# New transfer order and routing for the weights and embeddings of an encoder block, and four gate blocks formed during the LayerNorm

### Which function is being tuned?

```python
h = rms_norm(x, norm1_g)
z = einsum("bsd,dk->bsk", h, w_in)          # 1024 -> 3584: a, gate, pool, two gates of 1024
gates = sigmoid(z[..., c3:] + b_gate)
y_conv = conformer_conv(z[..., :c1], z[..., c1:c2], ...)   # GLU, depthwise conv 31, LayerNorm, silu, 512 -> 1024
y_pool = multiscale_pool(z[..., c2:c3], w_pool, pool_scale)
x = x + einsum("bsd,de->bse", gates[..., :D] * y_conv + gates[..., D:] * y_pool, w_out)
x = x + expert_choice_ffn(rms_norm(x, norm2_g), ...)       # 16 experts, 256 tokens each per sequence
g = sigmoid(rms_norm(x, norm3_g) @ w_ple_gate + b_ple_gate)
e = rms_norm(p @ w_ple, ple_norm_g)                        # p: 256 per token
x = rms_norm(x + g * e, final_g)
```

### Which lines change?

The inputs are laid out by the host so that each partition reads long runs: w_in in 28 column chunks in the order of use, and the other weights and p (now already transposed) by partition. The activations' first tiles are requested first; small constants wait until they are needed. The four chunks of w_in have semaphores of their own. The gate weights, the branch weights, the output weights and the conversions of expert weights are each issued behind one V read-back (v2). p is converted to bf16 by one transfer in memory, in the second sequence, and loaded whole before the routing. The routing steps then hold two matmuls of an embedding each, and further embeddings lie in its later waits. Four gate blocks, not one, are formed during the LayerNorm, in bank pairs 2/3 and 4/5. The casts of expert 1's first two matrices come before the gathers, and the staged loads of the expert after a converted one are requested before the converted one's own.

```diff
+CHUNKS = [c + i for i in range(4) for c in (4, 0, 8)] + list(range(12, 28))
 # sp_program
-        e.dma_start(out=colpack[:], in_=colpack_d).then_inc(sem["su"], 16)
-        e.dma_start(out=g2b[:], in_=gains[1, :].partition_broadcast(128)).then_inc(sem["su"], 16)
...
         for n in range(4):
             load_a(n)
+        e.dma_start(out=colpack[:], in_=colpack_d).then_inc(sem["su"], 16)
...
+        e.wait_ge(sem["ptc"], 16)
+        e.dma_start(out=pTall[:], in_=PTS).then_inc(sem["ept"], 16)
...
+        def load_w(ex, c12):
+            m, c = c12 // 4, c12 % 4
+            ch = 12 * ndirect(ex) + c12
+            if ch >= NST:
+                e.wait_ge(sem["wc"], ch - NST + 1)
+            e.dma_start(out=stage[ch % NST][:], in_=W32[m][ex, c * 256:(c + 1) * 256, :].rearrange("(k p) f -> p k f", p=128)).then_inc(sem["wl%d" % (ch % NST)], 16)
...
             if ex in CONV:
+                for c12 in range(NST):
+                    load_w(ex + 1, c12)
...
+            for c12 in range(NST if ex - 1 in CONV else 0, 12):
+                load_w(ex, c12)
 # pool_program
-        for c0 in (512, 0, 1024):
-            e.dma_start(out=WA[:, :, c0:c0 + 128], in_=w_in[:, c0:c0 + 128].rearrange("(k p) c -> p k c", p=128)).then_inc(sem["wk0"], 16)
+        def load_chunk(i):
+
+            e.dma_start(out=WA[:, 3 * i:3 * i + 3, :, :].rearrange("p j k c -> p j (k c)"),
+                        in_=w_in[3 * i:3 * i + 3, :, :].rearrange("j p f -> p j f")).then_inc(sem["wk%d" % i], 16)
+
+        def load_gates(q):
+
+            e.dma_start(out=WA[:, 12 + 4 * q:16 + 4 * q, :, :].rearrange("p j k c -> p j (k c)"),
+                        in_=w_in[12 + 4 * q:16 + 4 * q, :, :].rearrange("j p f -> p j f")).then_inc(sem["wgt"], 16)
...
+                if n == 7:
+                    load_chunk(1)
+                if n == 11:
+                    e.dma_start(out=TAPS, in_=taps_d).then_inc(sem["w48c"], 16)
+                if n == 15:
+                    load_chunk(2)
+                    load_chunk(3)
...
             if s == 0:
-                e.wait_ge(sem["v"], 4)
-                for k in range(8):
-                    e.dma_start(out=WA[:, k, 1536:3584], in_=w_in[k * 128:(k + 1) * 128, 1536:3584]).then_inc(sem["wgt"], 16)
...
+                for i in range(4):
+                    e.wait_ge(sem["v2"], 16 * (i + 1))
+                    if i < 2:
+                        load_gates(2 * i)
+                        load_gates(2 * i + 1)
+                    elif i == 2:
+                        e.dma_start(out=Wco[:].rearrange("p k c -> p (k c)"), in_=w_co).then_inc(sem["wrest"], 16)
+                        e.dma_start(out=Wpool[:].rearrange("p g c -> p (g c)"), in_=w_pool).then_inc(sem["wrest"], 16)
+                    else:
+                        e.dma_start(out=Wout[:].rearrange("p k c -> p (k c)"), in_=w_out).then_inc(sem["wol"], 16)
+                        for pos in range(3):
+                            convert(pos)
...
+            else:
+                for i in range(4):
+                    e.wait_ge(sem["v2"], 16 * (4 + i + 1))
+                    convert(6 + i)
...
+                e.dma_start(out=PTS, in_=p_in, max_dma_last_dim=2048).then_inc(sem["ptc"], 16)
+                for pos in range(10, 12):
+                    convert(pos)
...
-                if s == 0 and n % 2 == 0 and n < 10:
-                    convert(n // 2)
-                if s == 1 and n % 2 == 0 and n < 30:
-                    convert(n // 2)
+                if s == 0 and n < 6 and n % 2 == 0:
+                    convert(3 + n // 2)
+                if s == 1 and n < 21 and n % 2 == 0:
+                    convert(12 + (n - 16) // 2)
...
+        for c in range(8):
+            cast(1, c)
+        e.wait_ge(sem["hx"], 32)
+        e.wait_ge(sem["idx"], 1)
+        gather(0)
+        gather(1)
 # pe_program
+                bank = 4 if b == 0 and j % 2 == 1 else 2
+                back = 2 if b == 0 else 1
+                if J % 32 >= back:
+                    e.wait_ge(sem["gsa"], 2 * (J - back) + 1)
+                mm8(bank, 12 + j, b).then_inc(sem["gp"], 1)
...
             gate_products(0, 0)
+            gate_products(0, 1)
             for g in range(4):
...
+                if g % 2 == 1:
+                    gate_products(0, 2 + g // 2)
...
-                    if b + j > 0:
+                    if b >= 1:
                         gate_products(b, j)
                     branch_products(b, j)
+                    if b == 0 and 1 <= j < 5:
+                        gate_products(0, j + 3)
...
-                r = None
-                for q in range(2):
-                    r = e.transpose(out=psb(7)[:, q * 128:(q + 1) * 128], in_=pbc[k % 2][:, q * 128:(q + 1) * 128], identity=ident_bf[:])
-                r.then_inc(sem["etr"], 1)
...
         for k in range(NSTEP):
             e.wait_ge(sem["rb"], k + 1)
             e.matmul(psf(4)[:, 0:1], lhsT=sameq[:], rhs=cntT[:], start=True, stop=True).then_inc(sem["rn"], 1)
-            embed(k)
-        embed(NSTEP)
+            if k >= 4:
+                i = (k - 4) // 2
+                embed(i, k % 2, 2 * (i % 2), i - 1)
...
+        for i in range(26, 32):
+            for h in range(2):
+                embed(i, h, 2 if i % 2 == 0 else 6, i - 1 if i >= 27 else 0)
```

More of the change, by code:

```diff
@@ L234, in build @@
     candT, baseT, tmpT, cntT, needT = [rm.take(n, [128, 1], F32) for n in ("candT", "baseT", "tmpT", "cntT", "needT")]
[L237 to L242, removed]
+    pTall = at(88, "pTall", [128, 32 * 256], BF16)
+    Wple0 = rm.take("Wple0", [128, 2, D], BF16)
+    ejunk = rm.take("ejunk", [128, D], BF16)
     fw = Bump(nc, base, 8 * K, 56 * K)
@@ L361, in sp_program @@
                 continue
[L362 to L367, removed]
+            for c12 in range(NST if ex - 1 in CONV else 0, 12):
+                load_w(ex, c12)
         def load_f(i):
             e.dma_start(out=x2[i % NF][:, 0:D], in_=ACC[i * 128:(i + 1) * 128, :]).then_inc(sem["xld%d" % (i % NF)], 16)
-            e.dma_start(out=pT[i % NF][:], in_=PTS[i]).then_inc(sem["xld%d" % (i % NF)], 16)
-        e.wait_ge(sem["h2s0"], 16 * 16 + 16 * 16)
-        e.wait_ge(sem["h2s1"], 16 * 16 + 16 * 16)
+            e.dma_start(out=pT[i % NF][:], in_=PTS[:, i * 256:(i + 1) * 256]).then_inc(sem["xld%d" % (i % NF)], 16)
         e.wait_ge(sem["dn"], 8 * (NE - 1))
@@ new lines, in pool_program @@
+                if n == 7:
[5 more added lines that the diff above has]
+                    load_chunk(3)
+            for bb in range(4):
+                pool_block(s, 0, bb)
+            if s == 0:
+                for i in range(4):
[10 more added lines that the diff above has]
+                            convert(pos)
+                    if 1 <= i < 3:
@@ L525, in pool_program @@
                         for bb in range(4):
                             pool_block(s, i, bb)
+            else:
+                for i in range(4):
+                    e.wait_ge(sem["v2"], 16 * (4 + i + 1))
+                    convert(6 + i)
+                    if 1 <= i < 3:
+                        for bb in range(4):
+                            pool_block(s, i, bb)
+                e.dma_start(out=PTS, in_=p_in, max_dma_last_dim=2048).then_inc(sem["ptc"], 16)
+                for pos in range(10, 12):
+                    convert(pos)
@@ L558, in gather @@
                                      in_offset=bass.IndirectOffsetOnAxis(ap=idxT[:, q % 2, c:c + 1], axis=0)).then_inc(sem["xg%d" % sl], 16)
-        for k in range(2):
-            e.dma_start(out=Wple0[:, k, :], in_=w_ple[k * 128:(k + 1) * 128, :]).then_inc(sem["epw"], 16)
+        e.dma_start(out=Wple0[:].rearrange("p k f -> p (k f)"), in_=w_ple).then_inc(sem["epw"], 16)
         e.dma_start(out=lower[:], in_=lower_d).then_inc(sem["rtl"], 16)
@@ L578, in pool_program @@
                 gather(ex + 1)
-            if ex + 1 < NE:
+            if ex >= 1 and ex + 1 < NE:
                 for c in range(8):
@@ L595, in pool_program @@
                 e.wait_ge(sem["dn"], 8 * (NE - 1))
[L596 to L599, removed]
+                e.dma_start(out=Wpg[:].rearrange("p k f -> p (k f)"), in_=w_pg).then_inc(sem["wf"], 16)
+                e.dma_start(out=Wple[:].rearrange("p k f -> p (k f)"), in_=w_ple).then_inc(sem["wf"], 16)
         for k in range(4):
@@ L649, in transposes_a, with mm8 @@
             r.then_inc(sem["tr"], 1)
-        def mm8(bank, W, c0, b):
+        def mm8(bank, j, b):
             r = None
             for k in range(8):
-                r = e.matmul(psf(bank), lhsT=W[:, k, c0:c0 + 128], rhs=hT[:, k, b * 512:(b + 1) * 512], start=(k == 0), stop=(k == 7))
+                r = e.matmul(psf(bank), lhsT=WA[:, j, k, :], rhs=hT[:, k, b * 512:(b + 1) * 512], start=(k == 0), stop=(k == 7))
             return r
@@ L844, in pe_program, with embed, embed_pair @@
         barrier(e, 1)
-        def embed(k):
-            if k < 32:
-                e.wait_ge(sem["ec"], k + 1)
```

(65 more changed lines are left out.)

179 lines of the change are left out of this document (65 added, 114 removed), and 4 rows, old and new, of the table OP_SEMS.

### Where does the old version spend its time?

One profiled execution on the slowest core, in us unless ns is written; L12 is line 12 of the kernel. 1 busy time (PEld: TensorE's weight loads), 2 busy tenths in 40 slices (PEclk: granted clock), 3 DMA queues, 4 the chain that ended last, 5 costly groups with the idle time before them and its releaser, 6 DMA issues.

```text
span 2105.0 us, 26902 instructions; the slowest of 8 cores (2053.5 to 2105.0 us)
## 1 busy us (share of the span) xinstructions
PE 1695.2 (81%) x8794; PEld 809.3 (38%) x8794; DVE 791.0 (38%) x1146; ACT 625.1 (30%) x968; POOL 757.9 (36%) x705
## 2 busy tenths in 40 slices
PE   1856799957868999235549999979988999958997
PEld 0423344434434444123224444434434444423333
DVE  2536544544374544133352222212211111225776
ACT  2301433244123333134332222212211111216665
POOL 2465411022662111031124354464553662712332
PEclk9978799989988999655569999989998888989999
DMA  9482159973741899885129999999999999974553
GB/s 200 99 147 48 41 100 156 158 218 114 117 75 41 151 163 165 162 254 174 31 62 256 247 288 271 277 281 279 285 281 266 270 286 259 246 139 150 185 180 131
DMA packets 175863, 381.76 MB, mean 181 GB/s; under 512 B 36048, under 2 KB 84048, under 8 KB 175696
## 3 DMA queue, kind: packets, MB, share of 16 engines
q1 hardware_dynamic: 108000, 276.60, 42.3%
q0 software_dynamic: 58512, 97.14, 30.5%
q10 hardware_dynamic: 9216, 6.30, 1.1%
HBM read 344.21 MB, written 114.29 MB: 218 GB/s over the span
## 4 chain that ended last, share of the span: by engine, by line
PE 51%; DMA 28%; issue 6%; DVE 5%; POOL 4%; ACT 3%; SPq 2%; ACTq 0%; POOLq 0%; DVEq 0%
PE ps L654 12%; PE ps L960 7%; DMA acc_scr<-xtC 6%; PE ps L938 6%; PE ps L943 6%; PE ps L987 6%; DMA stage<-w_exp_gate 4%; PE ps L795 3%; DMA stage<-w_exp_down 2%; DMA stage<-w_exp_up 2%; DMA xg<-h_scr,idxT 2%; DMA V<-v_scr 2%; PE ps L776 2%; DMA pt_scr<-pTs 2%; PE ps L865 2%
## 5 line engine op out<-in xcount | busy, mean ns | idle before, releaser
L654 PE MATMUL ps<-hT,WA 128*128 128x512 bf16 x1792 | 421.0, 390 | 24.0 <-DVE hT L1243 9.2
L411 POOL CAST we<-stage 128x2048 bf16<-128x2048 f32 x132 | 261.2, 1984 | 195.7 <-DMA stage<-w_exp_gate 98.6
L654 PEld LDWEIGHTS ps<-hT,WA 128*128 128x128 bf16 x1792 | 176.2, 100 | 234.4 <-issue 48.7
L938 PE MATMUL ps<-xgT,we 128*128 128x512 bf16 x1024 | 252.8, 392 | 1.1 <-DVE xgT L1550 1.1
L943 PE MATMUL ps<-xgT,we 128*128 128x512 bf16 x1024 | 251.6, 390 | 0.0
L960 PE MATMUL ps<-we,hidT 128*128 128x512 bf16 x1024 | 244.4, 398 | 4.1 <-DVE hidT L1559 3.5
L1559 DVE TENSOR_TENSOR hidT<-ps,sge 128x512 bf16<-128x512 f32 x128 | 88.5, 692 | 373.9 <-PE ps L943 373.9
L424 POOL TENSOR_SCALAR st<-st 128x1 f32<-128x1 f32 x64 | 14.2, 222 | 485.6 <-ACT h2t L1043 411.0
L1181 ACT ACTIVATE sge<-ps 128x512 f32<-128x512 f32 x128 | 76.4, 597 | 378.6 <-PE ps L938 370.0
L592 POOL DMA_INDIRECT acc_scr<-ye,idxT x64 | 101.2, 1581 | 214.9 <-DVE ye L1566 174.2
L938 PEld LDWEIGHTS ps<-xgT,we 128*128 128x128 bf16 x1024 | 102.5, 100 | 129.7 <-issue 32.7
(11 more groups left out here) (200 smaller groups left out, 2135.5 us busy)
## 6 DMA issues: line engine op xcount, KB each, us to landing
stage<-w_exp_gate SPq DMA_DIRECT2D x44, 1024.0 KB
stage<-w_exp_up SPq DMA_DIRECT2D x44, 1024.0 KB
stage<-w_exp_down SPq DMA_DIRECT2D x44, 1024.0 KB
we<-w SPq DMA_DIRECT2D x15, 2048.0 KB, 33.9
xtA<-x SPq DMA_DIRECT2D x32, 512.0 KB, 10.2
xtC<-x SPq DMA_DIRECT2D x32, 512.0 KB, 6.6
acc_scr<-xtC SPq DMA_DIRECT2D x32, 512.0 KB, 11.4
x<-acc_scr SPq DMA_DIRECT2D x32, 512.0 KB, 3.5
```

What stands on the lines that cost most here:

```text
L411: e.tensor_copy(out=WE[ex % 2][c // 4][:, 2 * (c % 4):2 * (c % 4) + 2, :], in_=stage[ch % NST][:]).then_inc(sem["wc"], 1)
L654: r = e.matmul(psf(bank), lhsT=W[:, k, c0:c0 + 128], rhs=hT[:, k, b * 512:(b + 1) * 512], start=(k == 0), stop=(k == 7))
L938: r = e.matmul(psf(2 + f % 2), lhsT=Wg[:, k, f * 128:(f + 1) * 128], rhs=xgT[sl][:, k, :], start=(k == 0), stop=(k == 7))
```

### How fast was the old version?

| | before |
|---|---|
| median of 3 runs | 2093.0 us |
| profiled execution | 2106.98 us, span of the slowest core 2105.0 us |
| spans of the 8 cores | 2053.5 to 2105.0 us |
| granted clock of the 8 cores | 0.877 to 0.897 |
| TensorE busy | 1695.2 us (81%) |
| VectorE, ScalarE, GpSimd busy | 791.0, 625.1, 757.9 us |
| DMA | 381.76 MB, mean 181 GB/s |
| chain that ended last | PE 51%, DMA 28%, issue 6%, DVE 5%, POOL 4%, ACT 3% |

### What was predicted before the run?

Where the change acts, the prediction took the kernel to be bound by waits on transfers and short dependent chains. Its terms summed to 165 us, from 2093 to 1928 us; the forecast was 1930 us, range 1870 to 1995 us.

### Faster or slower?

Change in run time: -4.1%.

| | before | after |
|---|---|---|
| median of the runs | 2093.0 us | 2004.38 us (4 runs, 1999.12 to 2014.48) |
| ratio to before | | 0.9591, 95% interval 0.9525 to 0.9657 |
| profiled execution, span of the slowest core | 2106.98 us, 2105.0 us | 2014.48 us, 2012.7 us |
| spans of the 8 cores | 2053.5 to 2105.0 us | 1973.1 to 2012.7 us |
| granted clock of the 8 cores | 0.877 to 0.897 | 0.903 to 0.918 |

The change takes 4.1% off, about half of the 163 us forecast.

What follows compares the result with a forecast made beforehand.

Steps and rivals of the forecast that it cites:

- The start: Start of the kernel, where the first weights' transfer stands on the chain until 43.6 us: start near 30 us, 20 us less.
- The first sequence's V: First sequence: read-backs of scratch copy V cost TensorE 25.9 us; with gate weights starting after it, 25 us less.
- The second sequence's V and hb: Second sequence: waits on V (13.2 us) and hb (14.8 us), beside conversions now later or fewer: 20 us less.
- Gate blocks in the LayerNorm: Three more gate blocks move into each LayerNorm, where TensorE is partly idle: 12 us per sequence, 24 us less.
- The end of the second merge: End of the second sequence: 35.1 us wait for h2T, with three conversions remaining there instead of seven: 25 us less.
- Routing: 32 routing steps lose most of a transpose and round trip, about 1.3 us each: 42 us less, moved embeddings returning 6.
- Experts: Expert stretch: experts with late gathers (35.7 us) start with eight more chunks ready: 15 us less, bytes unchanged.
- The forecast's way to the other side: Gate weights and conversions hit later V read-backs or experts, clock falls: about 2060 us (within 2%, chance 0.05); new stall 2140.

### Why was the prediction wrong?

The direction was right and so was the largest part; the size was not: 163 us less were forecast (1930 us), 4.1% came (2004.38 us, outside 1870 to 1995 us). The main cause of the measured gain is p, transposed beforehand and converted in one transfer, which takes the transposes and round trips out of the 32 counting steps. With the old embedding code put back alone, the kernel took 2058.21 us against 2013.2 and 2019.18 us of two other variants on the same chip that kept the prepared p, and the stretch from the first step to the first expert product 195.8 us instead of 149.2 us (150.0 and 152.4 us in those two variants). This stretch gave 45.3 of the 88.4 us that the stretches gave in all.

The step that failed most is the second sequence's mixing: 20 us less were forecast from its waits on V and hb, and it took 20.7 us more, 41 of the 77 us by which the forecast sum (165 us) exceeds the sum of the stretches (88.4 us). The step overlooked that a transfer moved behind a wait delays the computing that stands behind it on the same engine.

- **The start, 20 us less.** Right, and larger: the first projection starts at 25.0 us instead of 50.0 us, the median of eight cores. Nothing of it was tried alone.
- **The first sequence's V, 25 us less.** The wait fell as forecast but not to nothing, from 25.9 to 9.9 us on the slowest cores, and the step fell at what it left out: the stretch gave 9.2 us, as a new wait on upad, the buffer that ScalarE fills and GpSimd's window means read, took 8.6 us there. GpSimd runs its instructions in order, and the change put the transfers' wait for V's read-back ahead of the window means that free upad. I read that move in the diff as one of transfers only. With the window means ahead again, the stretch fell by a further 12.0 us, both kernels timed on one chip. That the later start of the gate weights shortened the wait on V was not tried alone.
- **The second sequence's V and hb, 20 us less.** Wrong: the stretch grew by 20.7 us. Its V wait stayed (11.0 to 19.5 us, before 11.4 to 19.7 us), and so did the wait on hb (14.8 us before, 16.1 us after, from 400 to 640 us on the slowest cores). 17.3 us of upad wait came on top (16.3 to 20.2 us on the eight cores of a second profile). With the window means ahead the median stretch fell from 168.2 to 150.7 us, about what it was before the change (150.0 us); so the upad wait is nearly the whole loss. With four conversions moved from beside V to behind the LayerNorm, the V wait was 3.9 to 6.9 us on seven of eight cores, which shows that these conversions hold V up.
- **Gate blocks in the LayerNorm, 24 us less.** Mis-sized: with one block instead of four, the first sequence's LayerNorm was 2.3 us shorter and its merge 4 to 6.5 us longer, so three more blocks are worth 2 to 4 us there; in the second sequence nothing could be told. I had counted 12 us per sequence, more than the 10.4 us that three blocks take by the forecast's own price of 3.45 us each, which is the matmuls' time at full clock. Where the rest of these 10.4 us went was not shown; the slow clock on some cores is a part.
- **The end of the second merge, 25 us less.** Right in kind, 14.3 us in size. The 35.1 us from which the 25 us were taken were those of the slowest core, and 15.7 us of them lay inside the merge; behind the merge the eight cores waited 10.6 to 20.6 us, and 6.2 us after the change. The merges themselves gave 6.8 and 10.8 us that I had not counted apart from the gates.
- **Routing, 36 us less.** Right in its mechanism: 42.0 us in the steps, as forecast, and 3.3 us more behind them, where I had given 6 us away. That the 42 us came out to the figure is partly luck: VectorE's small update in each step became slower and took 11.3 us more on the slowest cores, which the forecast did not have.
- **Experts, 15 us less.** Wrong: 7.5 us more. The forecast said itself that this stretch keeps its bytes, and yet gave it 15 us for eight early chunks. From 1200 to 1600 us the transfers' share is 1.00 to 1.02 on the slowest core. With the early casts, the early gathers and the new load order undone, the first expert product came 11.7 us later, counted from the first step, and the expert stretch was 9.3 us shorter, on cores 4 to 7 against the same four of a variant on the same chip that kept them (the one with one gate block). From the first step to the last expert product it was 921.3 us against 917.6 us, and 924.2 us in another variant that kept them. So the experts start earlier and end at the same time: this is enough to account for the growth of 7.5 us. Whether it is the bytes alone or also the new order, in which TensorE waits 20.0 us on converted weights requested behind four staged loads, was not separated.

The forecast's way to the other side had the conversions hit V and the experts, and the clock fall. The first came in part, by the figures above. The clock did not fall: 0.903 to 0.918 was granted after the change, 0.877 to 0.897 before.

The upad wait explains the stretches, but not most of the missing time at the end. In a pair on one chip, taking it away won 29.5 us in the mixing and lost 17.8 us in the second merge, and the kernel went from 1998.81 to 1990.05 us, with ranges of single runs that overlap. On two of the eight cores, the slowest among them, nothing was won in the second sequence, as the wait on V grew to 39.2 and 36.5 us. Behind the missing time stands what I had not put into the sum at all: conversions, p, loads and stores in the second sequence have to fit somewhere, and GpSimd can stand still while it issues them. With four conversions more in the second merge, in place of beside V, the merge was 28.8 us longer and the kernel 38 us slower: GpSimd stood for 57.7 to 77.3 us between two issues there, on every core, and TensorE waited up to 52.3 us at a time on core 0 for values that come by way of it. Waits on transfers were each counted as if they could be removed alone.

### What carries over to other kernels?

When a diff moves a transfer behind a wait on an in-order engine, list what else that engine does after the wait and who needs it; a compute block standing behind the wait is delayed as well. The issue itself can be such a wait: look at the issuing engine's idle time between two issues before more of them are put into a stage. Add up what must be moved in the whole stage before taking single waits on transfers off the time: here 60% of what was won upstream came back in the next merge. Take the size of a wait from all cores, and only from the stretch that the step is about. Work prepared once, which shortens a chain of dependent steps, paid as counted (1.3 us a step).

### What did the runs show of the hardware that was not expected?

GpSimd stops at some issues of a converting transfer: 8.9 us in the changed kernel's second sequence on core 4, and 71.4 us in the second merge on core 0 when four conversions were moved there, each stop ending 0.5 to 0.6 us after an earlier transfer of its own landed. The profile names nothing that it waited for.

Two VectorE operations changed speed with what GpSimd did beside them. The LayerNorm's normalising step took 1043 ns before and 542 ns after, on the slowest cores, where the window means of the last channel block now wait until it is done; this was in the diff and not in the forecast. In the kernel before, the five of each 16 steps that ran ahead of the window means took 539 to 548 ns, the eleven beside them 850 to 1497 ns. Before, 190 to 240 us:

```profile
L1292 DVE TENSOR_SCALAR xh<-R,mv,lrs 128x512 bf16<-128x512 f32 x16 | 15.5, 1043 | 0.2 <-POOL lrs L533 0.2
```

After, 165 to 210 us:

```profile
L1315 DVE TENSOR_SCALAR xh<-R,mv,lrs 128x512 bf16<-128x512 f32 x16 | 7.7, 542 | 7.5 <-PE ps L831 7.3 <-POOL lrs L551 0.2
```

That fits the LayerNorm of 14.2 us with one gate block, against 18.7 us before with one, 4.5 us less, though this wait was not tried alone. In the counting steps it went the other way: the one-element update of candT took 365 ns by the mean before and 855 ns after, on the slowest cores. The trace settles why. An update that met no cast by GpSimd took 218 to 222 ns in every profile; one that started inside a cast with more than 0.2 us to go ended with it, within 4 to 17 ns; and where the update had started first, it kept its 219 ns. On core 4 after, start and us:

```profile
898.22 1.90 POOL L415 CAST we<-stage 128x2048 bf16<-128x2048 f32 x1 [1.74 <-DMA stage<-w_exp_up]
898.44 1.68 DVE L1514 SCALAR_TENSOR_TENSOR candT<-tmpT,steps,candT 128x1 f32<-128x1 f32 x1
...
920.01 0.22 DVE L1514 SCALAR_TENSOR_TENSOR candT<-tmpT,steps,candT 128x1 f32<-128x1 f32 x1
```

Of the 23 updates 2 to 5 met a cast before, by core, 17 to 19 after the change, and 9 to 11 in the kernel with the early casts undone. The tmpT operation stayed at 157 to 160 ns in all of them. So the steps gave 42.0 us although 11.3 us (19.7 less 8.4 us) went to this.

The Trainium skill's page "GPSIMD Engine Reference", section "Specifications", says that the two engines share their SBUF interfaces and contend where VectorE reads two SBUF inputs or runs in a two-port mode. The trace agrees for candT, which reads tmpT and candT and slowed, and for tmpT, which reads ps and didn't; it does not show which mode the normalising step was in.

The kernel before took 2093.0 and 2093.16 us on two occasions and 2117.88 us on a third, 1.2% more; differences of that size between two kernels can only be told when both are timed on the same occasion.
